# Attention scores with the low half of q on 64 rows of the array, two groups of keys at a time

### Which function is being tuned?

```python
s = jnp.einsum('bhcqd,bhckd->bhcqk', q_blk, kh) * scale
causal = kpos[None, :] <= qpos[:, None]
s = jnp.where(causal, s, NEG_INF)
p = jax.nn.softmax(s, axis=-1)
a = p[:, :, 0] - lam * p[:, :, 1]
return jnp.einsum('bhqk,bhkv->bqhv', a, vh)
```

### What was edited?

High and low keys of a chunk swap halves from one chunk to the next (`key_half`). `q2` holds the low half of q in both halves of the partitions and no zeros, so the two memsets go and VectorE makes four more subtractions of 64 x 512. The score products are issued in another order: first the products with `q1` of all chunks of a call, then those with `q2`, each on the 64 rows that hold the high keys of its chunk. The multiplication by the gain (`o_gain`) of a head is moved behind the next row maximum.

```diff
+def key_half(n):
+    return slice(n % 2 * HD, (n % 2 + 1) * HD)
...
-                    if n == STAT["own", 2]:
-                        for r in range(2):
-                            pool.memset(f32(q2[r]), 0.0).then_inc(q2_zeroed, 1)
...
-                        done = act.activation(kst[part, c:COMPS:2, t], by_block(ps[part, 2]), ACT.Copy)
+                        done = act.activation(kst[key_half(t // 4), c:COMPS:2, t], by_block(ps[part, 2]), ACT.Copy)
...
                     dve.wait_ge(q_hi_done, r + 1)
-                    dve.wait_ge(q2_zeroed, 2)
                     for c in range(2):
                         part = slice(c * HD, (c + 1) * HD)
-                        done = dve.scalar_tensor_tensor(q2[r][part, c], by_block(ps[part, Q_BANK[r]]), HD ** -0.5,
-                                                        f32(q1[r][part, c]), ALU.mult, ALU.subtract)
+                        for half in range(2):
+                            done = dve.scalar_tensor_tensor(q2[r][half * HD:(half + 1) * HD, c], by_block(ps[part, Q_BANK[r]]),
+                                                            HD ** -0.5, f32(q1[r][part, c]), ALU.mult, ALU.subtract)
...
-                        part, other = slice(c * HD, (c + 1) * HD), slice((1 - c) * HD, (2 - c) * HD)
-                        done = dve.tensor_tensor(kst[other, c:COMPS:2, t], by_block(ps[part, 2]),
-                                                 f32(kst[part, c:COMPS:2, t]), ALU.subtract)
+                        part, high, low_ = slice(c * HD, (c + 1) * HD), key_half(t // 4), key_half(t // 4 + 1)
+                        done = dve.tensor_tensor(kst[low_, c:COMPS:2, t], by_block(ps[part, 2]),
+                                                 f32(kst[high, c:COMPS:2, t]), ALU.subtract)
...
                     row_max((h, 1, 0))
+                    if h >= 2:
+                        o_gain(*normed(h - 1))
                     low(h - 1)
...
                     combine(h, 1)
-                    o_gain(*normed(h))
+                o_gain(*normed(HEADS - 1))
...
-                        keys = kst[:, 2 * h + c, 4 * n:4 * n + 4]
-                        pe.matmul(ps[:, bank], q1[r][:, c, h], keys, start=True, stop=False)
-                        pe.matmul(ps[:, bank], q2[r][:, c, h], keys, start=False, stop=True).then_inc(scores_mm, 1)
+                        pe.matmul(ps[:, bank], q1[r][:, c, h], kst[:, 2 * h + c, 4 * n:4 * n + 4], start=True, stop=False)
+                    for n in ns or range(CHUNKS[r]):
+                        high = key_half(n)
+                        pe.matmul(ps[:, CHUNK_BANK[first_chunk(i) + n]], q2[r][high, c, h], kst[high, 2 * h + c, 4 * n:4 * n + 4],
+                                  start=False, stop=True).then_inc(scores_mm, 1)
```

More of the change, by code:

```diff
@@ L330, in build @@
         ps = stack.enter_context(nc.psum_tensor("banks", [P, 8, BANK], F32))
-        const_done, q2_zeroed = sem("const_done"), sem("q2_zeroed")
+        const_done = sem("const_done")
         gain_in, small_in = sem("gain_in"), sem("small_in")
```

### What did one profiled run look like?

The page is one execution under the profiler, slowest core; times in us unless marked ns, Lnnn a source line. Parts: engine busy times, 40 slices in busy tenths (PEclk is TensorE's granted clock), DMA queues, the critical chain, the costliest instruction groups (busy, mean ns, idle before and its releaser), DMA issues.

```text
span 595.9 us, 8717 instructions; the slowest of 8 cores (593.2 to 596.5 us)
## 1 busy us (share of the span) xinstructions
PE 584.6 (98%) x3508; PEld 519.6 (87%) x3508; DVE 370.2 (62%) x539; ACT 309.1 (52%) x507; POOL 35.0 (6%) x83
## 2 busy tenths in 40 slices
PE   8999999999999999999999999999999999999996
PEld 7878898888888888889988999988999998998994
DVE  4666863845755588677756866647754645545524
ACT  5676651454556437677664854535645445345322
POOL 0004010000000000010002100000001000000001
PEclk9999999999999999999999999999999999999999
DMA  8998526423333432233886492552795676675501
GB/s 220 302 312 206 162 75 134 105 76 85 102 115 82 115 97 70 72 95 117 228 250 199 150 288 90 177 141 71 200 268 168 196 203 167 190 210 167 142 0 70
DMA packets 26743, 91.14 MB, mean 153 GB/s; under 512 B 7984, under 2 KB 9008, under 8 KB 19920
## 3 DMA queue, kind: packets, MB, share of 16 engines
q1 hardware_dynamic: 26704, 90.60, 53.4%
HBM read 89.54 MB, written 1.05 MB: 152 GB/s over the span
## 4 chain that ended last, share of the span: by engine, by line
PE 92%; DMA 4%; SPq 2%; DVE 1%; ACT 1%; issue 0%; POOL 0%; DVEq 0%; POOLq 0%; ACTq 0%
PE banks L156 27%; PE banks L158 27%; PE banks L157 27%; PE banks L1536 4%; DMA x_row<-in_x 4%; PE banks L1526 2%; PE banks L1516 2%; PE banks L1517 2%; PE banks L1493 1%; SPq L464 1%; PE banks L1673 0%; SPq L461 0%; ACT x_row L649 0%; SPq L452 0%; PE banks L1758 0%
## 5 line engine op out<-in xcount | busy, mean ns | idle before, releaser
L1284 DVE TENSOR_TENSOR ring_lo<-raws,ring_hi 128x2048 fp32r<-128x2048 f32 x52 | 117.6, 2288 | 34.6 <-ACT ring_hi L763 34.6
L156 PE MATMUL banks<-w_lo,x_hi 128*128 128x512 f32 x256 | 102.0, 398 | 1.5 <-DVE x_lo L1017 1.0
L763 ACT ACTIVATE ring_hi<-raws 128x2048 fp32r<-128x2048 f32 x52 | 97.9, 1914 | 6.8 <-DMA raws<-in_stream 4.5
L158 PE MATMUL banks<-w_hi,x_lo 128*128 128x512 f32 x256 | 99.9, 390 | 0.0
L157 PE MATMUL banks<-w_hi,x_hi 128*128 128x512 f32 x256 | 99.7, 390 | 0.0
L158 PE MATMUL banks<-hT_hi,ring_lo 128*128 128x256 f32 x304 | 86.0, 283 | 0.0
L156 PE MATMUL banks<-hT_lo,ring_hi 128*128 128x256 f32 x304 | 86.0, 283 | 0.0
L157 PE MATMUL banks<-hT_hi,ring_hi 128*128 128x256 f32 x304 | 86.0, 283 | 0.0
L156 PEld LDWEIGHTS banks<-hT_lo,ring_hi 128*128 128x128 f32 x304 | 58.3, 192 | 0.5
L157 PEld LDWEIGHTS banks<-hT_hi,ring_hi 128*128 128x128 f32 x304 | 58.3, 192 | 0.5
L156 PEld LDWEIGHTS banks<-w_lo,x_hi 128*128 128x128 f32 x256 | 48.1, 188 | 11.7 <-DVE x_lo L1017 1.4
(11 more groups left out here) (219 smaller groups left out, 1148.5 us busy)
## 6 DMA issues: line engine op xcount, KB each, us to landing
raws<-in_stream SPq DMA_DIRECT2D x52, 1024.0 KB, 6.5
x_row<-in_x SPq DMA_DIRECT2D x16, 512.0 KB, 6.0
x_raw<-in_xT SPq DMA_DIRECT2D x14, 512.0 KB, 4.2
keys_raw<-in_w_in SPq DMA_DIRECT2D x12, 512.0 KB, 9.9
keys_raw<-in_w_in SPq DMA_DIRECT2D x8, 256.0 KB, 7.5
own_raw<-in_own_xT SPq DMA_DIRECT2D x4, 288.0 KB, 13.0
x_raw<-in_xT SPq DMA_DIRECT2D x4, 256.0 KB, 7.3
own_rows<-in_own_x SPq DMA_DIRECT2D x1, 1024.0 KB, 9.3
```

What stands on the lines that cost most here:

```text
L156: pe.matmul(out, w_hi, x_lo, start=start, stop=False)
L158: return pe.matmul(out, w_lo, x_hi, start=False, stop=stop)
L763: act.activation(ring_hi[ring_slot(j)], raws[raw_slot(j)], ACT.Copy).then_inc(ring_hi_done, 1)
L1284: dve.tensor_tensor(ring_lo[ring_slot(j)], raws[raw_slot(j)], f32(ring_hi[ring_slot(j)]), ALU.subtract).then_inc(ring_lo_done, 1)
```

### How long did it take before?

| | before |
|---|---|
| median of 3 runs | 600.2 us (597.64 to 676.15) |
| profiled execution, its time | 598.68 us |
| its span (slowest core) | 595.9 us on the page, 8717 instructions |
| span of the cores | 593.2 to 596.5 us |
| TensorE busy | 584.6 us (98%), 3508 matmuls |
| VectorE busy | 370.2 us (62%) |
| ScalarE busy | 309.1 us (52%) |
| GpSimd busy | 35.0 us (6%) |
| granted TensorE clock, both dies | 0.998 |

### What happened to the run time?

New time over old: 1.0046, so close to no change.

The changed kernel is slower. Twelve runs of it have a median of 601.29 us and twelve of the kernel before one of 598.37 us; the ratio is 1.0046 with a 95% interval of 1.0036 to 1.0055, or about 2.75 us on 598.4 (2.2 to 3.3 by the interval): within 2%, but clear of noise. The profiled execution takes 600.51 us, its slowest core spans 598.6 us. Executions in which one die ran slower than the other are left out of every ratio here, so the experiments are given by their ratios.

A forecast was written before the change was run, and what follows sets the result against it. TensorE was taken to set the end, with 92% of the last chain. Pairs save at most 5.1 us, height changes cost 4.4 us, about -0.7 us on 598.7: 598.0 us, range 593.5 to 602.0.

The forecast's parts named there:

- what a pair saves: Score products on TensorE: if two 64-row products run side by side, one is free; 22 pairs at 0.23 us, at most 5.1 us.
- the price of a change of height: TensorE score stretches: changing product height there and back costs up to 0.29 us, taken as 0.22, or 4.4 us in all.
- the one place with 32-row products: Earlier trace: two 32-row then two 128-row products take 0.73 us, against 0.44 us for four without such a change.
- should hide behind the products of 512 columns: TensorE score stretches: part of the 0.29 us per change there and back is hidden, leaving 0.22 us.
- the count: Score stretches on TensorE: 20 stretches, each changing the height of the product twice.
- the work beside TensorE: VectorE: four more subtractions, the dropped zeroing and the later gain multiplication lie off the path; no size given.
- nearly in full: TensorE's instruction stream where scores are made: time saved or spent shows nearly in full at the end; 92% of chain.
- The strongest other way named: TensorE array: halves do not run at once, nothing gained, changes cost 5.8 us, end about 605 us; no separate chance given.
- If the changes of height were free: TensorE score stretches: with no cost for height changes, the kernel would end at 593.7 us.

### Why was the prediction wrong?

The prediction said 598.0 us, 0.7 less than the 598.7 of the profiled execution; the change made the kernel 2.75 us slower (ratio 1.0046), at 601.3 us. The time lies in the stated range of 593.5 to 602.0, but on the other side of the time before. The sum was 5.1 us saved by 22 pairs of products of 64 rows that run at once, less 4.4 us for 20 times going to that height and back.

**Main cause.** Each time TensorE goes from products of 128 rows to products of 64 rows and back, it loses about 0.40 us, and the change does so 18 times, while a pair of products that run at once saves 0.23 us, and there are 22 pairs. In the traces the stretches of score products (those that follow each other without others between them) grew by 1.9 us in sum, from 27.7 to 29.6, and the waits of TensorE for copied transposes by another 0.8, from 0.85 to 1.64. The stage of the scores, from the first score product to the second product behind the last, went from 142.26 to 145.02 us, as much as the kernel. With the products of 64 rows put back to full height alone, the kernel took the time of the kernel before (ratio 1.0001, 0.9983 to 1.0018), and the stage fell from 145.02 to 142.53 us. With eight more changes of height and no other product, the stretches of scores grew by 3.1 us, 0.39 each.

**Right: what a pair saves.** "22 pairs, at most 22 x 0.23 = 5.1 us saved" held. With all high keys in one half of the array, so that no two products can run at once, the stretches of the changed kernel grew by another 5.0 us.

**Wrong, the deciding step: the price of a change of height.** The prediction bounded going there and back at 0.29 us from the one place with 32-row products, took 0.22 because part "should hide behind the products of 512 columns", and came to 4.4 us. The trace after shows 0.40 us, or about 7 us in all instead of 4.4, and none of it was seen to hide: the weights of a product are normally loaded 0.22 us ahead, under the product before it, and at a change of height the load waits and starts with its own product. The bound was too low: it came from a place that goes to 32 rows, with products of 16 and 128 columns, and the price of going to 64 rows among products of 512 columns is higher. Which of the two differences makes it so stays open, since no run here varies one of them alone. The Trainium skill, "TensorEngine Tiling (Array Packing)", section Tiling Modes, has the rule without a price: a change of mode drains the engine. The trace agrees, with those 0.40 us. Where transposes of 128 columns follow a stretch with one pair, it loses 0.12 us instead of 0.18, so the price there is 0.35 us; that speaks for the length of the products.

**Wrong, but small: the count.** The prediction counted 20 stretches; there are 18 calls that make scores and go to 64 rows once each (8 with two chunks of 512 keys, 6 with four, and four pieces of the two split rows). 18 x 0.40 - 5.1 is +2.1 us; with the cheaper ends before transposes the trace gives +1.9.

**Wrong: the work beside TensorE.** The prediction put VectorE's part "off the path". For the added subtractions and the dropped zeroing no run shows otherwise. But it did not see the order: issuing the products with the high half of all four chunks first makes the first chunk complete later, and with it the row maximum, the exponentials and the transposes. In a stretch where the kernel before begins its row maximum 0.74 us after the first score product (266.87 to 267.61), the changed kernel does so after 1.67 us (268.45 to 270.12), and TensorE waits twice for 0.82 us for a copied transpose where it had waited once for 0.85 us. With all products at full height, the new order alone costs 1.03 us of the stage against the order chunk by chunk. Nor does time in TensorE's stream show "nearly in full": with the 5.0 us more in the stretches without pairs the stage grew by 3.2 us, since those waits went. The moved gain works the other way: with order and height of before and the rest of the change kept, the kernel took 0.9981 of the time before (0.9967 to 0.9996), and the stage was 0.76 us shorter.

In sum, put in one after the other, by the stage of the scores: -0.76 for the rest of the change, +1.03 for the order, +2.49 for the 64 rows with their pairs (1.7 in the stretches, the rest mostly in the waits). These are differences of four traces and so add up to the +2.76 between the first and the last; in another order the parts could differ, since the waits depend on all of them. That the moved gain is what brings the -0.76 is read from VectorE's timeline and not run alone.

**The strongest other way named** was that the halves do not run at once, with 605 us. They do run at once; the kernel is slower all the same. The kernel with all high keys in one half is that case, and took 605.5 us (ratio 1.0119, 1.0082 to 1.0156). That this meets the 605 is in part luck: the changes of height cost 6.9 us in the stretches instead of 5.8, and the wait of 0.85 us for a transpose went. If the changes of height were free, the prediction's own sum gives 593.6 us and not 593.7.

### What carries over to other kernels?

Pairing products of 64 rows is worth one product of the pair, and each passage to 64 rows and back costs 0.35 to 0.42 us here, with one, two or four products of 64 rows between: with products of 0.23 us a stretch needs two pairs to come out even, and more to gain. So collect many pairs behind one change of height, or leave the array as it is. No stretch here has more than two pairs, so a gain from more was not measured. When products are reordered for the array's sake, look at which result becomes ready later and who waits for it.

### What did the runs show of the hardware that was not expected?

Across a change of height the weights are not loaded ahead, in either direction: in the first stretch of the changed kernel the loads of the first 64-row product and of the first 128-row product behind it start with their products (141.91 and 142.33), while two loads of 64 rows for the two halves take 0.19 us together, the time of one. A lone 64-row product among 128-row ones costs 0.42 us more than a 128-row one in its place (1.10 against 0.68 us). And time added to TensorE in this stage came back in part: with all high keys in one half the stretches took 5.0 us more and the stage only 3.2, and the waits for the transposes, 1.64 us, were gone.
